# A blocked MLP of seven products: another order of the products, turned signs, and the weight sums moved from GpSimd to VectorE

## The edit

The seven products of a pair come in another order: M1, M5, M2, M4 of the pair before, M6, M3, M7; the last pair of a block has an order of its own, which ends in M4. M1, M6, M7 and M4 go on adding in one bank, M5 with M3 in a second, and M2 has the third alone. To make that possible the weights of M6, M7 and M4 are taken with a minus sign, in the split itself. ScalarE now copies out M1, M5, M6 and M4, and VectorE adds M2, M3 and M7 to the copies. The sums of weights stand on VectorE, between its splits; GpSimd has none. TensorE waits at the end of a block's up half for the last three reads, and the norm's factor is made at other places of the first block: its root and reciprocal with M3 of pair 1, its spreading after M7 of that pair. Left out here are the declarations of the semaphores, the size of the scratch tile and VectorE's wait for the input that is loaded again.

```diff
@@ -88,12 +88,13 @@
 C_OUT0 = C_HEAD + 3 * RET_HEADS
 C_MLP0 = C_OUT0 + KT
-C_K1 = C_MLP0 + 2 * KT * FB
+C_K1 = C_MLP0 + KT * FB
 
 
 PAIRS_FB = KT // 2
 PRODUCTS = 7 * PAIRS_FB
 SUMS = ("M5", "M7", "M6", "M3")
+MINUS = ("M6", "M7", "M4")
 HALF_SLOTS = 2 * SLOTS
 EARLY = HALF_SLOTS - 1
@@ -101,9 +102,10 @@
 
     order = []
-    for j in range(PAIRS_FB):
-        order += [(j, "M1"), (j, "M5"), (j, "M6")] + [(j - 1, "M4")] * (j > 0) + [(j, "M2"), (j, "M7"), (j, "M3")]
-    return order + [(PAIRS_FB - 1, "M4")]
+    for j in range(PAIRS_FB - 1):
+        order += [(j, "M1"), (j, "M5"), (j, "M2")] + [(j - 1, "M4")] * (j > 0) + [(j, "M6"), (j, "M3"), (j, "M7")]
+    j = PAIRS_FB - 1
+    return order + [(j, "M1"), (j, "M5"), (j - 1, "M4"), (j, "M6"), (j, "M2"), (j, "M7"), (j, "M3"), (j, "M4")]
 
 
...
@@ -267,7 +269,7 @@
         c1 = [m(c_at + WIN * i, WIN) for i in (0, 1)]
         c2 = [m(c_at + WIN * (2 + i), WIN) for i in (0, 1)]
-        SQ1, SS2 = c1, m(0, WIN)
+        SQ1, SS2 = [m(12160 + WIN * i, WIN) for i in (0, 1)], m(0, WIN)
         scaled = [m(c_at + WIN * (4 + i), WIN) for i in (0, 1)]
         diff, diff_g, b22_g, *t_sum = (m(c_at + WIN * 4 + HW * i, HW) for i in range(6))
...
@@ -474,34 +476,8 @@
             pool.wait_ge(pv_done, WB * RET_HEADS)
             for k in range(KT):
-                pool.dma_start(X[:, k, :], x_in[k, :, PRE:S]).then_inc(x_again[k], 16)
-
-            def sum_weights(fb, j):
-
-                x = PRODUCTS * fb
-
-                def put_sum(to, a, b):
-                    a, b = product_raw(fb, j, a), product_raw(fb, j, b)
-                    pool.tensor_tensor(product_raw(fb, j, to), a, b, ALU.add).then_inc(up_sum, 1)
-
-                for u in up_units(fb, j):
-                    pool.wait_ge(raw_landed[LAND[u][0]], 16 * landing(u))
-                if j or fb:
-                    pool.wait_ge(up_ready, x + AT[j - 1, "M5"] + 1 if j else x - PRODUCTS + AT[PAIRS_FB - 1, "M5"] + 1)
-                put_sum("M5", "M7", "M4")
-                count = len(SUMS) * (PAIRS_FB * fb + j)
-                pool.wait_ge(up_sum, count + 1)
-                put_sum("M7", "M7", "M1")
-                pool.wait_ge(up_sum, count + 2)
-                pool.wait_ge(up_ready, x + AT[j, "M1"] + 1)
-                put_sum("M6", "M5", "M1")
-                pool.wait_ge(up_sum, count + 3)
-                pool.wait_ge(up_ready, x + AT[j, "M2"] + 1)
-                put_sum("M3", "M6", "M2")
-
-            for fb in range(FB):
-                for j in range(PAIRS_FB):
-                    sum_weights(fb, j)
+                pool.dma_start(X[:, k, :], x_in[k, :, PRE:S]).then_inc(x_again[k // 4], 16)
+
             pool.wait_ge(r_ready, 3)
             for n in range(2 * PAIRS):
@@ -693,56 +669,71 @@
             t1, t2 = slice(HALO, HALO + HW), slice(HALO + HW, HWIN)
 
-            def product(fb, j, name, bank, start, hi, lo, ready=None):
+            def product(fb, j, name, bank, start, of, ready=None):
 
                 x = PRODUCTS * fb + AT[j, name]
                 pe.wait_ge(up_ready, x + 1)
                 for m in range(PAIRS_FB):
                     if ready is not None and fb == 0 and j == 0:
                         pe.wait_ge(ready, m + 1)
-                    for i, (w, b) in enumerate(((0, hi(m)), (0, lo(m)), (1, hi(m)))):
+                    hi, lo = of(m)
+                    for i, (w, b) in enumerate(((0, hi), (0, lo), (1, hi))):
                         last = pe.matmul(up_ps(j, bank), product_w(x, w)[:, P * m:P * (m + 1)], b,
                                          start=start and m == 0 and i == 0, stop=(m == PAIRS_FB - 1 and i == 2),
                                          skip_group_check=True)
                 last.then_inc(up_done, 1)
 
-            def up_m4(fb, j):
-
-                pe.wait_ge(c22_made, PAIRS_FB * fb + j + 1)
-                product(fb, j, "M4", 2, False, lambda m: T_hi[:, 2, m, :], lambda m: T_lo[:, 2, m, :], t4_ready)
+            def left(k):
+                return G_hi[:, k, t1], G_lo[:, k, t1]
+
+            def right(k):
+                return G_hi[:, k, t2], G_lo[:, k, t2]
+
+            def summed(i, m):
+                return T_hi[:, i, m, :], T_lo[:, i, m, :]
 
             for fb in range(FB):
-                for j in range(PAIRS_FB):
+                for j, name in ORDER:
                     pair = PAIRS_FB * fb + j
-                    c = C_MLP0 + 2 * KT * fb + 2 * j
-                    if j >= 2:
-                        pe.wait_ge(c11_read, pair - 1)
-                    product(fb, j, "M1", 0, True, lambda m: G_hi[:, 2 * m, t1], lambda m: G_lo[:, 2 * m, t1], first_ready)
-                    if j:
-                        pe.wait_ge(unit_read, c - 2 if j == 1 else c - 3)
-                    product(fb, j, "M5", 1, True, lambda m: G_hi[:, 2 * m, t2], lambda m: G_lo[:, 2 * m, t2], first_ready)
-                    if j >= 2:
-                        pe.wait_ge(unit_read, c - 2)
-                    product(fb, j, "M6", 2, True, lambda m: T_hi[:, 0, m, :], lambda m: T_lo[:, 0, m, :], t2_ready)
-                    if j:
-                        up_m4(fb, j - 1)
-                    pe.wait_ge(q_kept, pair + 1)
-                    product(fb, j, "M2", 0, False, lambda m: G_hi[:, 2 * m + 1, t1], lambda m: G_lo[:, 2 * m + 1, t1],
-                            b2_ready)
-                    pe.wait_ge(u_made, pair + 1)
-                    product(fb, j, "M7", 2, False, lambda m: T_hi[:, 1, m, :], lambda m: T_lo[:, 1, m, :], t3_ready)
-                    pe.wait_ge(v_made, pair + 1)
-                    product(fb, j, "M3", 1, False, lambda m: G_hi[:, 2 * m + 1, t2], lambda m: G_lo[:, 2 * m + 1, t2])
-                    if fb == 0 and j == 0:
+                    c = C_MLP0 + KT * fb
+                    if name == "M1":
+                        if j >= 2:
+                            pe.wait_ge(c21_made, pair - 1)
+                        product(fb, j, name, 0, True, lambda m: left(2 * m), first_ready)
+                    if name == "M5":
+                        if j == 1:
+                            pe.wait_ge(unit_read, c)
+                        if j >= 2:
+                            pe.wait_ge(c12_made, pair - 1)
+                        product(fb, j, name, 2, True, lambda m: right(2 * m), first_ready)
+                    if name == "M2":
+                        if j >= 2:
+                            pe.wait_ge(q_read, pair - 1)
+                        product(fb, j, name, 1, True, lambda m: left(2 * m + 1), b2_ready)
+                    if name == "M6":
+                        pe.wait_ge(q_kept, pair + 1)
+                        product(fb, j, name, 0, False, lambda m: summed(0, m), t2_ready)
+                    if name == "M3":
+                        pe.wait_ge(r_kept, pair + 1)
+                        product(fb, j, name, 2, False, lambda m: right(2 * m + 1))
+                    if name == "M7":
+                        pe.wait_ge(u_kept, pair + 1)
+                        product(fb, j, name, 0, False, lambda m: summed(1, m), t3_ready)
+                    if name == "M4":
+                        pe.wait_ge(c22_made, pair + 1)
+                        product(fb, j, name, 0, False, lambda m: summed(2, m), t4_ready)
+                    if fb == 0 and (j, name) == (0, "M7"):
                         norm_sums(1, WB, bank=0)
-                    if fb == 0 and j == 1:
+                    if fb == 0 and (j, name) == (1, "M7"):
                         norm_spread(1, WB, bank=0)
-                up_m4(fb, PAIRS_FB - 1)
                 if fb == 0:
                     pe.wait_ge(r_ready, 2)
+                pe.wait_ge(c12_made, PAIRS_FB * (fb + 1))
+                pe.wait_ge(q_read, PAIRS_FB * (fb + 1))
+                pe.wait_ge(c21_made, PAIRS_FB * (fb + 1))
                 for n in range(KT):
                     i = 2 * KT * fb + KT + n
-                    col_unit(U_MLP0 + i, C_MLP0 + i, A_hi, A_lo, first=0,
+                    col_unit(U_MLP0 + i, C_MLP0 + KT * fb + n, A_hi, A_lo, first=0,
                              ready=(lambda k, fb=fb: (a_ready, KT * fb + k + 1)) if n == 0 else None)
 
@@ -988,7 +979,8 @@
                 elif name in SUMS:
                     act.wait_ge(up_sum, len(SUMS) * pair + SUMS.index(name) + 1)
-                act.copy(blocks4(product_w(x, 0)), product_raw(fb, j, name)).then_inc(up_hi, 1)
+                act.activation(blocks4(product_w(x, 0)), product_raw(fb, j, name), ACT.Copy,
+                               scale=-1.0 if name in MINUS else 1.0).then_inc(up_hi, 1)
 
             def split(u):
@@ -1130,10 +1122,15 @@
             def tile_hi(fb, n):
 
-                c_tile = (c1, c2)[n % 2][n // 2 % 2]
-                act.wait_ge(unit_read, C_MLP0 + 2 * KT * fb + n + 1)
-                cols = slice(0, WIN) if n % 2 else slice(HW, WIN)
-                link(act.activation(c_tile[:, cols], c_tile[:, cols], ACT.Relu))
```

(100 more changed lines are left out.)

## What the kernel has to compute

```python
def squared_relu_mlp(h, w1, w2):
    return jnp.square(jax.nn.relu(h @ w1)) @ w2
...
        x = x + squared_relu_mlp(rms_norm(x, ffn_norm[layer]), w_ffn_in[layer], w_ffn_out[layer])
```

## The kernel as it stood

| | us |
|---|---|
| time, median of 3 runs | 984.58 (984.03 to 985.27) |
| the profiled execution, its own time | 983.62 |
| its span, slowest core | 981.8 |
| spans of the eight cores | 977.5 to 981.8 |
| TensorE matmuls busy | 968.1 (99%) |
| VectorE busy | 622.5 (63%) |
| ScalarE busy | 458.6 (47%) |
| GpSimd busy | 105.1 (11%) |
| share of the chain that ended last: TensorE, line 704 | 20% |

### One profiled run, no edit

The page is one execution under the profiler, slowest core; times in us unless marked ns, Lnnn a source line. Parts: engine busy times, 40 slices in busy tenths (PEclk is TensorE's granted clock), DMA queues, the critical chain, the costliest instruction groups (busy, mean ns, idle before and its releaser), DMA issues.

```text
span 981.8 us, 14885 instructions; the slowest of 8 cores (977.5 to 981.8 us)
## 1 busy us (share of the span) xinstructions
PE 968.1 (99%) x6086; PEld 915.3 (93%) x6086; DVE 622.5 (63%) x862; ACT 458.6 (47%) x728; POOL 105.1 (11%) x97
## 2 busy tenths in 40 slices
PE   8999999999999999999999999999999999999997
PEld 7899999999989999999999999999988899978885
DVE  5676677666867635763477446766543375579886
ACT  5612233334546512571157213753433454579975
POOL 0000000010133012401232014300000010000000
PEclk9999999999999999999999999999999999999999
DMA  8421111242112420242023212232153191287995
GB/s 263 165 66 43 55 54 65 65 162 75 44 47 83 129 87 22 86 130 84 24 86 118 99 44 65 68 127 86 65 180 115 59 301 57 68 294 248 339 319 186
DMA packets 32515, 114.73 MB, mean 117 GB/s; under 512 B 3920, under 2 KB 5072, under 8 KB 32320
## 3 DMA queue, kind: packets, MB, share of 16 engines
q1 hardware_dynamic: 29808, 103.30, 32.1%
q0 software_dynamic: 2496, 10.47, 3.4%
q10 hardware_dynamic: 144, 0.02, 0.0%
HBM read 113.25 MB, written 0.52 MB: 116 GB/s over the span
## 4 chain that ended last, share of the span: by engine, by line
PE 93%; DMA 3%; DVE 2%; ACT 1%; issue 0%; SPq 0%; ACTq 0%; DVEq 0%
PE PS L535 41%; PE PS L704 20%; PE PS L548 18%; PE PS L808 5%; DMA raw<-weights 3%; PE PS L880 2%; PE PS L540 2%; PE PS L870 1%; PE PS L857 1%; PE PS L855 1%; PE PS L590 1%; DMA M<-x_in 1%; DVE more L1339 0%; PE PS L617 0%; PE PS L614 0%; PE PS L603 0%
## 5 line engine op out<-in xcount | busy, mean ns | idle before, releaser
L1006 ACT CAST W_hi<-raw 128x1024 fp32r<-128x1024 f32 x92 | 96.1, 1050 | 152.9 <-PE PS L535 110.1
L535 PE MATMUL PS<-A_hi,W_hi 128*128 128x320 f32 x640 | 146.0, 309 | 0.0
L535 PE MATMUL PS<-A_lo,W_hi 128*128 128x320 f32 x640 | 145.8, 309 | 0.0
L535 PE MATMUL PS<-A_hi,W_lo 128*128 128x320 f32 x640 | 145.7, 309 | 0.0
L1339 DVE TENSOR_TENSOR W_lo<-raw,W_hi 128x1024 fp32r<-128x1024 f32 x92 | 112.1, 1221 | 45.4 <-ACT W_hi L1006 44.2
L535 PEld LDWEIGHTS PS<-A_lo,W_hi 128*128 128x128 f32 x640 | 107.1, 188 | 0.0
L535 PEld LDWEIGHTS PS<-A_hi,W_lo 128*128 128x128 f32 x640 | 107.0, 188 | 0.0
L535 PEld LDWEIGHTS PS<-A_hi,W_hi 128*128 128x128 f32 x640 | 106.9, 188 | 0.0
L991 ACT CAST W_hi<-raw 128x512 fp32r<-128x512 f32 x96 | 56.1, 620 | 80.5 <-PE PS L535 35.5
L1564 DVE TENSOR_TENSOR W_lo<-raw,W_hi 128x512 fp32r<-128x512 f32 x96 | 69.1, 737 | 38.0 <-ACT W_hi L991 38.0
L1669 DVE TENSOR_TENSOR M<-PS,R 128x640 f32<-128x640 f32 x32 | 26.4, 825 | 103.3 <-PE PS L535 103.3
(11 more groups left out here) (282 smaller groups left out, 2073.3 us busy)
## 6 DMA issues: line engine op xcount, KB each, us to landing
raw<-weights SPq DMA_DIRECT2D x140, 512.0 KB, 3.4
X<-weights SPq DMA_DIRECT2D x29, 512.0 KB, 11.3
in_g<-weights SPq DMA_DIRECT2D x18, 512.0 KB, 10.2
M<-bias_in POOLq DMA_DIRECT2D x13, 320.0 KB, 5.1
X<-x_in SPq DMA_DIRECT2D x8, 320.0 KB, 9.2
X<-x_in POOLq DMA_DIRECT2D x8, 320.0 KB, 8.9
M<-x_in SPq DMA_DIRECT2D x8, 192.0 KB, 8.9
M<-rot POOLq DMA_DIRECT2D x1, 1024.0 KB, 6.0
```

The lines of the kernel that those rows point to most:

```text
L535: last = pe.matmul(PS[:, pair_of(c) + half, 0:width], w[:, P * k:P * (k + 1)], x[:, k, first + width * half:first + width * (half + 1)], s ...
L1006: act.copy(w_part(u, 0), landed_at(u)).then_inc(w_hi, 1)
```

## Timing with the edit

About level: a run takes 0.41% more time than it did.

| | before | after |
|---|---|---|
| time, median of 5 runs each | 985.27 us | 988.45 us (987.46 to 989.87) |
| ratio after / before | 1 | 1.0041 (95% interval 1.0026 to 1.0056) |
| span of the profiled execution | 981.8 us | 986.7 us |
| spans of the eight cores | 977.5 to 981.8 us | 983.3 to 986.7 us |
| TensorE matmuls busy | 968.1 us | 968.8 us |

What follows compares the result with a forecast made beforehand. TensorE's matmul stream was taken to set the time, other engines costing only its waits. Terms: -0.7 - 1.0 (clock) + 2.6 (down half) + 1.6 (reciprocal) = +2.5 us, so 987.1 us, range 982.5 to 989.7.

Steps and rivals of the forecast that it cites:

- nothing but TensorE's waits counts: Whole kernel: other engines cost only what they make TensorE wait; GpSimd's sums and their move to VectorE count nothing themselves.
- the waits before the down half: Down projection starts only after the last M4 is read: about 0.65 us, four times, adding 2.6 us.
- the wait for the reciprocal: Norm's reciprocal moves to one product before its use, behind VectorE's sums and a ScalarE tile: 1.6 us of wait added.
- The forecast's 1.1: Before the change, the norm's reciprocal was said to be done 1.1 us before TensorE needed it.
- the wait left at the first pair: First block's start: ScalarE copy for M7 1.1 us late, 0.5 us before M6 and M3; 1.6 us replace 2.3.
- the clock: First block's start, slowest core: the granted clock's fall to its lower level vanishes, saving about 1.0 us.
- the saving at the first pair: Start of the first block: shorter TensorE waits, counted as -0.7 us, apart from the clock.
- the direction: Whole kernel: slower, +2.5 us; slower by over 0.2% was given a chance of 0.48.

## Afterwards

### Why the prediction was right

The forecast was 987.1 us against 984.58, slower by 2.5 us. The kernel became slower by 0.41% (interval 0.26% to 0.56%), about 4.0 us, to a median of 988.45 us.

**The main cause** is two places where TensorE now waits in its own program. Before the down half of each of the four blocks it waits, 0.7 to 0.8 us by idle time, until the last product, M4, has been read out of its bank; and in the first block it waits 2.4 us for a reciprocal that VectorE makes for the norm. With only the first wait moved behind the next unit, which writes other banks, the kernel took 0.9998 of the time before instead of 1.0041. With only the use of the reciprocal moved two products later it took 1.0001. With both it took 0.9962 (0.9950 to 0.9974), faster than before the change: the order and the banks as such are a gain, and the two waits are the whole of the loss and more.

**Right: nothing but TensorE's waits counts.** GpSimd lost 89 us of work, 105.1 to 15.8, VectorE's busy time grew by 3 us and ScalarE's by 10, and TensorE's own busy time moved by 0.7. With the sums put back on GpSimd the kernel took 1.0055 of the time before, no better.

**Right, but undersized: the waits before the down half.** Forecast 4 x 0.65 = 2.6 us; the profile shows 2.8 us of idle time, and by matmuls missing in a window 4 x 0.88 = 3.5 us are lost. The forecast counted the read, 0.44 us, and 0.2 us of hand-over. In the first of the four waits the read begins 0.34 us after the start of M4's last matmul, and the down half 0.32 us after the read's end: 1.10 us from start to start, where two matmuls of an unbroken stream start 0.146 us apart. Part of what was left out is the overlap of neighbouring matmuls: each is recorded as 0.31 us, and when the stream stops, the last one's tail is no longer hidden. The Trainium skill, TensorE: Matmul & The Clock Gate, "Step-by-step: what each phase is for", says that a following matmul hides the drain of the one before, and that a lone one cannot; the trace agrees, with 0.95 us lost at a wait that reads 0.79.

**Undersized: the wait for the reciprocal.** Forecast 1.6 us, measured 2.4, or 2.6 by matmuls. The forecast blamed VectorE's new sums and a ScalarE tile. Only the tile was right: three ScalarE operations on it end at 295.67, VectorE's two operations for it and for a split follow, and the reciprocal runs at 297.05, 2.2 us after TensorE had finished the product in front at 294.87. The root that the reciprocal reads is late too: it stands behind the same tile and ends at 295.88, so even a reciprocal right behind it would have left over 1 us of wait, by an estimate from these times. With the sums back on GpSimd the wait was 2.4 us still. (Before the change the reciprocal ended 0.9 us before its use; the forecast's 1.1 is counted from its start.)

**Oversized: the wait left at the first pair.** The forecast let M7, the last product of the first pair, wait 1.1 us for a ScalarE copy that stands behind the splits and sums of the next pair, with 0.5 us more in front of two other products: 1.6 us in place of the 2.3 before. The mechanism is there, but it costs 0.4 us, and nothing else is waited for in that pair. Timeline after, core 3:

```profile
277.71 0.68 DVE L1570 TENSOR_TENSOR sum<-raw 128x512 f32<-128x512 f32 x1
278.49 0.63 ACT L982 ACTIVATE W_hi<-sum 128x512 fp32r<-128x512 f32 x1 [1.41 <-DVE sum L1570]
279.55 0.41 ACT L1162 COPY M<-PS 128x320 f32<-128x320 f32 x1
280.01 0.42 PE L681 MATMUL PS<-T_hi,W_hi 128*128 128x320 f32 x1 [0.43 <-ACT M L1162]
```

ScalarE's split waits for VectorE's sum, and the copy stands behind that split and one more. With the sums back on GpSimd the same copy ran at 278.80, and M7 did not wait. What the first pair won in all is seen by counting matmuls from before its start to its end. Core 0, which had no fall of the clock, before (the window, its length, then TensorE's busy time with the count of its matmuls):

```profile
264.00:290.00 26.00, 23.77 (x162) 23.25 (x161) 19.35 (x31) 14.62 (x28) 9.29 (x7) 1.00 0.12 41
```

The same core after:

```profile
264.00:290.00 26.00, 25.57 (x176) 25.30 (x176) 22.32 (x39) 15.91 (x31) 0.00 (x0) 1.00 0.20 62
```

Fourteen matmuls more are 14 x 0.146 = 2.0 us won, where the forecast had 0.7.

It is tempting to give the credit to GpSimd's silence. A sum of 128x320 elements that VectorE makes for the first pair ran beside a GpSimd sum before the change; timelines before, GpSimd and VectorE:

```profile
272.77 1.29 POOL L485 TENSOR_TENSOR raw<-raw 128x512 f32<-128x512 f32 x1
272.79 1.62 DVE L1590 SCALAR_TENSOR_TENSOR M<-X,gains,M 128x320 f32<-128x320 f32 x1
```

The same operation after, with GpSimd idle:

```profile
271.76 0.55 DVE L1614 SCALAR_TENSOR_TENSOR M<-X,gains,M 128x320 f32<-128x320 f32 x1
```

It took 1.62 us, ending 0.35 us after GpSimd's sum, and takes 0.55 us now. The Trainium skill, SBUF — State Buffer, "SBUF: two separate sides", describes a port pair that VectorE and GpSimd lock for a whole instruction when VectorE reads two inputs from this memory and GpSimd reads it too; the two timelines agree, at 1.62 against 0.55 us. But this is not what removed the wait: with the sums back on GpSimd the operation took 1.33 us again, and yet 178 matmuls ran in the same window and the 2.0 us did not come back. The new order of the products removed them.

**Wrong: the clock.** The forecast let the fall of the granted clock vanish with the old wait, for 1.0 us. It moved behind the new one. Before the change four of the eight cores showed a clock of 0.86 over 12 us behind the wait between the products; after it four showed 0.86 behind the wait for the reciprocal, each with about ten matmuls fewer than the others, 1.5 us. The 1.0 us was short as well: it set 34 matmuls in 6 us against the 41 of full length that would fit, but five of the matmuls there are short ones, and cores without the fall show 44 or 45. With the reciprocal used two products later no core showed the fall. The Trainium skill, TensorE: Matmul & The Clock Gate, "What's actually happening", says that idleness brings the clock to its lower level; here a wait of 2.0 to 2.4 us did so on some cores and not on others, and waits of 0.8 us on none.

**Summed anew by matmuls:** the first pair -2.0 us; the reciprocal +2.6; the down half +3.5; the clock's fall the same before and after: 0. That gives +4.1 us, where 4.0 were measured (2.6 to 5.5). With both waits moved, what is left is the first pair's 2.0 us and the 1.5 us of the clock's fall, -3.5 us, where -3.7 were measured. The forecast's +2.5 came from errors of either sign: the two new waits short by 0.9 and 1.0 us, 1.0 us for a clock that did not recover, and the saving at the first pair short by 1.3. That the last two nearly cancel is luck; the direction is owed to the two new waits, which the forecast had named.

What stays open: why the clock fell on some cores and not on others, and why the forecast's estimates at the first pair were so long, since it does not say how it came to them.

### What to carry to other kernels

On an engine that is busy 99% of the time, look for the waits that a change puts into that engine's own program, one by one: where in the other engine's order the awaited result stands, and what the next work really needs. A wait for a buffer's reader belongs in front of the first work that writes that buffer, not at the end of the phase. Size a stop of the matmul stream by the matmuls missing in a window that holds the whole stop, not by its idle time, and add what the clock takes if the stop is long; taking one such stop away can pay one and a half times what the wait shows.

### What the runs showed of the hardware

- Whether the granted clock falls behind a wait differs between the cores of one execution of the same program: 2.4 us of wait brought it down on cores 1 to 4 of the changed kernel, and on cores 2, 3, 4 and 7 in the run with the four waits moved. The metric is the slowest core, so it pays the fall when its slowest core has it: 1.5 us here.
- A GpSimd sum of 128x512 elements took 1.3 to 1.6 us; the same sum on VectorE took 0.69 us, and VectorE's neighbours of 0.55 and 0.69 us no longer grew to 1.6. VectorE took over 64 such sums, 44 us of work, and its busy time grew by only 3 us. Part of the difference is that its 112 splits of these weights, no longer beside GpSimd, took 77 us in all instead of 91; another part that ScalarE took over two of its five reads per pair.
